# Rows of x asked for ahead of the f weights, pooling by running sums behind the scans, and another order of units and gates

## The diff under test

The first two tiles of x and the sample and meta rows are asked for before the f weights, whose cast now waits until the second tile has landed; the v cast no longer waits for the fourth tile. A Sigmoid activation on a small tile enters ScalarE's queue at once. The trailing sums over 8 and 16 tokens, which were 3 and 4 doubling additions, become a reduction of the history and one scan; pooling operations enter VectorE's queue 1.5 to 4.9 units behind their u unit. The units of v, u and q, which were v u v u v u v u q q q q, come as v v u v u v q q u q u q; the product of q with its decay enters 1.5 units later. The exponential of the last head and what follows it move back by a unit. The second four gb gates come after merges 0, 1, 3 and 5 instead of 0 to 3. The two halves of the first output tile are interleaved and have a bank each. The sample update does four heads in two operations instead of four, and its loads and steps are earlier.

```diff
+        def x_rows(g, t):
+            r0 = (g * 4 + t) * 128
+            return xp[r0:r0 + 128, :]
+
+        def x0load(t):
+            P.add("sp", lambda h: h.dma_start(out=x0[t], in_=x_rows(0, t)), writes=r_x0[t].bufs, dma=True)
+        x0load(0)
         P.add("sp", lambda h: h.dma_start(out=pk, in_=pack), writes=[b_pk], dma=True)
+        x0load(1)
...
-        load_block("f")
+        i_sp = xslot()
+        b_meta = Buf("meta")
+        P.add("sp", lambda h: h.dma_start(out=xr[i_sp][0:16, :], in_=xs), writes=r_x[i_sp].bufs, dma=True)
+        P.add("sp", lambda h: h.dma_start(out=xr[i_sp][16:32, :], in_=meta), writes=[b_meta], dma=True)
+        for t in (2, 3):
+            x0load(t)
+        P.add("pool", lambda h: h.dma_start(out=wblk[SLOT["f"]], in_=w_in[:, 1024:1536].rearrange("(k p) n -> p k n", p=128), max_dma_last_dim=4096),
+              reads=r_x0[1].bufs, writes=r_w[SLOT["f"]].bufs, dma=True)
...
+        P.add("act", lambda h: h.activation(out=st[:, 56:58], in_=eps, func=AF.Sigmoid), reads=[b_eps], writes=[b_st[7]])
...
-            ops = []
             w = WINDOWS[gg]
-            src, bsrc, off = u, bu, 0
-            k = 1
-            j = 0
-            while k < w:
-
-                dst, bd = ptmp[j], r_pt[j].bufs
-                lo = 16 + 2 * k - 1
-                ops.append(lambda dst=dst, bd=bd, lo=lo, src=src, bsrc=bsrc, off=off, k=k: tt(dst[:, lo - 16:528], src[:, lo - off:544 - off], src[:, lo - k - off:544 - k - off], ALU.add, bsrc, bd))
-                src, bsrc, off = dst, bd, 16
-                k *= 2
-                j ^= 1
-
-            def end():
-                P.add("dve", lambda h: h.scalar_tensor_tensor(out=poolT[:, gg, 0:512], in0=src[:, 32 - off:544 - off], scalar=1.0 / w, in1=u[:, 32:544], op0=ALU.mult, op1=ALU.subtract),
+            d0, b0_ = ptmp[0], r_pt[0].bufs
+            d1, b1_ = ptmp[1], r_pt[1].bufs
+            first, mid, end = [], [], []
+            if g > 0:
+                first.append(lambda: P.add("dve", lambda h: h.tensor_copy(out=u[:, 16:32], in_=hist[:, gg, :]), reads=[b_hist], writes=bu))
+            src, bsrc = (d0, b0_) if w == 2 else (d1, b1_)
+            if w == 2:
+                mid.append(lambda: tt(d0[:, 16:528], u[:, 32:544], u[:, 31:543], ALU.add, bu, b0_))
+            elif w == 4:
+                mid.append(lambda: tt(d0[:, 1:528], u[:, 17:544], u[:, 16:543], ALU.add, bu, b0_))
+                mid.append(lambda: tt(d1[:, 16:528], d0[:, 16:528], d0[:, 14:526], ALU.add, b0_, b1_))
+            else:
+
+                mid.append(lambda: P.add("dve", lambda h: h.tensor_reduce(out=d1[:, 15:16], in_=u[:, 32 - w:32], axis=mybir.AxisListType.X, op=ALU.add), reads=bu, writes=b1_))
+                mid.append(lambda: P.add("dve", lambda h: h.tensor_tensor_scan(out=d1[:, 16:528], data0=u[:, 32:544], data1=u[:, 32 - w:544 - w], initial=d1[:, 15:16], op0=ALU.add, op1=ALU.subtract),
+                                         reads=bu + b1_, writes=b1_))
+
+            def fin():
+                P.add("dve", lambda h: h.scalar_tensor_tensor(out=poolT[:, gg, 0:512], in0=src[:, 16:528], scalar=1.0 / w, in1=u[:, 32:544], op0=ALU.mult, op1=ALU.subtract),
                       reads=bsrc + bu, writes=[r_pool.bufs[gg]])
                 if g == 0:
                     P.add("dve", lambda h: h.tensor_copy(out=u_s[:, gg, :], in_=u[:, 0:16]), reads=bu, writes=[b_us])
                 P.add("dve", lambda h: h.tensor_copy(out=hist[:, gg, :], in_=u[:, 528:544]), reads=bu, writes=[b_hist])
-            ops.append(end)
-            if g > 0:
-                P.add("dve", lambda h: h.tensor_copy(out=u[:, 16:32], in_=hist[:, gg, :]), reads=[b_hist], writes=bu)
-            for n, op in enumerate(ops):
-                tl.later(0.35 * n, op)
+            a, b = ((4.9, 4.9), (3.4, 3.5), (1.5, 2.5), (3.2, 4.1))[gg]
+            for op in first + mid:
+                tl.later(a, op)
+            tl.later(b, fin)
...
-            for k in range(4):
-                P.add("dve", lambda h, k=k: h.scalar_tensor_tensor(out=ss[j][:, k, :], in0=ps[:, pv, k * 128:(k + 1) * 128], scalar=sk[:, k, b:b + 1], in1=ss[j][:, k, :], op0=ALU.mult, op1=ALU.add),
-                      reads=[b_ps[pv], b_sk] + r_ss[j].bufs, writes=r_ss[j].bufs)
+            pV = ps[:, pv, :].rearrange("p (h n) -> p h n", h=4)
+            tt(pV, pV, sk[:, :, b:b + 1].to_broadcast([128, 4, 128]), ALU.mult, [b_ps[pv], b_sk], [b_ps[pv]])
+            tt(ss[j], pV, ss[j], ALU.add, [b_ps[pv]] + r_ss[j].bufs, r_ss[j].bufs)
...
             def u_q(m):
                 def ev(o, b, v2):
                     act(v2(q32[:, m, dcol:544]), o, AF.Silu, b, [r_q.bufs[m]])
-                    prep_q(m)
+                    tl.later(1.5, lambda: prep_q(m))
...
-                pieces = [(0, 5, r_mT.bufs[0:5])] + [(k, k + 1, [r_mT.bufs[k]]) for k in range(5, 8)] if t == 0 else [(0, 8, r_mT.bufs)]
-                tm(lambda k: mT[:, k, c:c + rows], 8, lambda k: wo[:, k, half * 512:(half + 1) * 512], rows, ev, r_wo.bufs, pieces)
+                tm(lambda k: mT[:, k, c:c + rows], 8, lambda k: wo[:, k, half * 512:(half + 1) * 512], rows, ev, r_wo.bufs, [(0, 8, r_mT.bufs)])
+
+            def u_o0():
+
+                X, bX = xi[0]
+                b = banks(2)
+                for k0, k1 in ((0, 6), (6, 7), (7, 8)):
+                    for half in range(2):
+                        def mm(h, k0=k0, k1=k1, half=half):
+                            for k in range(k0, k1):
+                                i = h.matmul(ps[:, b + half, :], lhsT=mT[:, k, 0:128], rhs=wo[:, k, half * 512:(half + 1) * 512], start=(k == 0), stop=(k == 7))
+                            return i
+                        P.add("pe", mm, reads=r_mT.bufs[k0:k1] + r_wo.bufs, writes=[b_ps[b + half]])
+                for half in range(2):
+                    tt(X[:, half * 512:(half + 1) * 512], ps[:, b + half, :], X[:, half * 512:(half + 1) * 512], ALU.add, [b_ps[b + half]] + bX, bX)
...
-                    z = 23 + 3.1 * b
+                    z = 20.4 + 2.7 * b
                     b_ = 8 * (g - 1) + b
-                    A(z - 4, lambda b_=b_: sample_load(b_))
+                    A(z - 3.2, lambda b_=b_: sample_load(b_))
...
-            B(3, lambda: (prep_k(g, 2), prep_exp(g, 3), prep_D(g)))
-            B(4, lambda: prep_k(g, 3))
-            B(5, lambda: prep_E(g))
+            B(3, lambda: prep_k(g, 2))
+            B(4, lambda: prep_exp(g, 3))
+            B(5, lambda: (prep_k(g, 3), prep_D(g)))
+            B(6, lambda: prep_E(g))
...
-                z = 15.6 + e + 3.4 * t
+                z = 15.7 + e + 3.4 * t
...
-            for t in range(4):
-                U(lambda: u_v(t))
-                U(lambda: u_u(t))
             activate(r_q)
-            for m in range(4):
-                U(lambda: u_q(m))
+            for fn, i in ((u_v, 0), (u_v, 1), (u_u, 0), (u_v, 2), (u_u, 1), (u_v, 3), (u_q, 0), (u_q, 1), (u_u, 2), (u_q, 2), (u_u, 3), (u_q, 3)):
+                U(lambda: fn(i))
...
-                    U(lambda: u_gb(m + 4))
+                if m in (0, 1, 3, 5):
+                    U(lambda: u_gb({0: 4, 1: 5, 3: 6, 5: 7}[m]))
...
-                U(lambda: u_o(t, 0))
-                U(lambda: u_o(t, 1))
+                if t == 0:
+                    U(u_o0, 2.0)
+                else:
+                    U(lambda: u_o(t, 0))
+                    U(lambda: u_o(t, 1))
                 tl.later(1, lambda t=t: h2_a(t))
...
-        P.add("pool", lambda h: h.dma_start(out=wblk[SLOT["v"]], in_=w_in[:, 1536:2048].rearrange("(k p) n -> p k n", p=128), max_dma_last_dim=4096),
-              reads=r_x0[3].bufs, writes=r_w[SLOT["v"]].bufs, dma=True)
         m3 = mk(3)
+        load_block("v")
```

More of the change, by code:

```diff
@@ L896, in sample_finish2 @@
             act(obT[:, :, 512:528], psT[:, 4:8, 0:16], AF.Copy, [b_pT[1]], [r_ob.bufs[4]])
-        def x_rows(g, t):
-            r0 = (g * 4 + t) * 128
-            return xp[r0:r0 + 128, :]
         def group(g):
@@ L1128, in group @@
                 U(lambda: u_yb(m), 0.5)
-                if m < 4:
-                    U(lambda: u_gb(m + 4))
+                if m in (0, 1, 3, 5):
+                    U(lambda: u_gb({0: 4, 1: 5, 3: 6, 5: 7}[m]))
             nt = 5 if last else 4
@@ L1167, in load_h2_first @@
             load_h2(0)
[L1170 to L1178, removed]
         def mk(t):
             if t < 0:
-                return rms1(xr[i], r_x[i].bufs + [b_meta], 32, 4, hT[0][:, :, 0:32], r_hT[0].bufs[4], False, None, True)
+                return rms1(xr[i_sp], r_x[i_sp].bufs + [b_meta], 32, 4, hT[0][:, :, 0:32], r_hT[0].bufs[4], False, None, True)
             return rms1(x0[t], r_x0[t].bufs, 128, t, hT[0][:, :, 32 + 128 * t:160 + 128 * t], r_hT[0].bufs[t], False, (xn0[t], r_xn0[t].bufs[0]), True)
```

## What the kernel has to compute

```python
h = _rmsnorm(x, g_mix)
z = h @ w_in                                   # 1024 -> 4608
u, q, f, v, og, ga, gb = jnp.split(z, offs, axis=-1)
# branch A: trailing means over 2/4/8/16 tokens in 4 channel groups, minus the token
pooled = _pool_mix(u_cat, pos)
ya = einsum(pooled, w_pool) * pool_scale @ w_a
# branch B: gated linear recurrence, 4 heads, dk = dv = 128
fg = lb + (1.0 - lb) * jax.nn.sigmoid(f); kh = 1.0 - fg; gh = jnp.log(fg)
S, o = _hgrn_scan(S0, silu(q), kh, v, gh)
yb = (_rmsnorm(o, g_onorm) * silu(og)) @ w_b
m = sigmoid(ga) * ya + sigmoid(gb) * yb
x = x + m @ w_out
h2 = _rmsnorm(x, g_mlp)
x = x + jnp.square(jax.nn.relu(h2 @ w_up)) @ w_down     # d_ff 4096
y = _rmsnorm(x, g_final)
```

## Where the time went without the edit

| what | before |
|---|---|
| median of 3 runs (lowest to highest) | 994.69 us (994.2 to 999.44) |
| the profiled execution | 994.46 us, span 992.9 us on its slowest core |
| spans of the cores | 972.5 to 992.9 us, granted clock 0.956 to 0.986 |
| TensorE matmul (PE) | 910.5 us busy, 92% of the span |
| VectorE (DVE), ScalarE (ACT), GpSimd (POOL) | 43%, 36%, 12% |

### One profiled run, no edit

The page is one execution under the profiler, slowest core; times in us unless marked ns, Lnnn a source line. Parts: engine busy times, 40 slices in busy tenths (PEclk is TensorE's granted clock), DMA queues, the critical chain, the costliest instruction groups (busy, mean ns, idle before and its releaser), DMA issues.

```text
span 992.9 us, 15149 instructions; the slowest of 8 cores (972.5 to 992.9 us)
## 1 busy us (share of the span) xinstructions
PE 910.5 (92%) x5004; PEld 460.7 (46%) x5004; DVE 429.3 (43%) x738; ACT 359.4 (36%) x629; POOL 119.1 (12%) x190
## 2 busy tenths in 40 slices
PE   1788999699999898988999999999999999999995
PEld 1455654244343443434544444444444444588542
DVE  3464653735538355574454421344224422233122
ACT  2444525445235454364313331333123321333132
POOL 3011420014300144012430000000000000000000
PEclk9999999988888789999999999999999999999998
DMA  8999714044540337597869943240032002110011
GB/s 163 205 153 139 131 60 148 1 108 101 144 158 1 96 85 159 176 169 102 123 105 226 180 86 85 85 87 1 26 103 85 1 1 79 49 44 2 27 64 65
DMA packets 81481, 94.91 MB, mean 96 GB/s; under 512 B 27741, under 2 KB 62173, under 8 KB 81388
## 3 DMA queue, kind: packets, MB, share of 16 engines
q1 hardware_dynamic: 57420, 63.52, 21.8%
q0 software_dynamic: 23984, 30.41, 21.7%
HBM read 92.35 MB, written 26.11 MB: 119 GB/s over the span
## 4 chain that ended last, share of the span: by engine, by line
PE 75%; DVE 9%; issue 6%; ACT 5%; DMA 3%; POOL 2%; DVEq 0%; SPq 0%; ACTq 0%; POOLq 0%
PE ps L567 43%; PE ps L1278 19%; PE ps L579 8%; ACT arena L545 4%; DVE arena L548 3%; DMA arena<-xp 2%; DVE arena L648 1%; POOL arena L548 1%; DMA arena<-x1d 1%; DVE arena L668 1%; DVE arena L1289 1%; PE ps L724 0%; DVE arena L861 0%; PE ps L593 0%; PE ps L859 0%
## 5 line engine op out<-in xcount | busy, mean ns | idle before, releaser
L567 PE MATMUL ps<-arena 128*128 128x512 bf16 (+2 forms) x2720 | 514.9, 348 | 22.9 <-ACT arena L545 19.9
L567 PEld LDWEIGHTS ps<-arena 128*128 128x128 bf16 x2720 | 265.7, 100 | 244.0 <-issue 84.8
L545 ACT ACTIVATE arena<-ps 128x512 f32<-128x512 f32 (+7 forms) x328 | 191.1, 597 | 318.2 <-PE ps L567 235.3
L545 ACT ACTIVATE arena<-arena 128x1024 bf16<-128x1024 f32 (+7 forms) x233 | 153.2, 665 | 295.8 <-DVE arena L1289 89.5
L548 DVE TENSOR_TENSOR arena<-arena 128x512 bf16<-128x512 f32 (+6 forms) x242 | 166.8, 695 | 142.5 <-ACT arena L545 133.6
L1278 PE MATMUL ps<-arena 128*128 128x512 bf16 x1024 | 222.0, 379 | 0.0
L1278 PEld LDWEIGHTS ps<-arena 128*128 128x128 bf16 x1024 | 100.0, 98 | 121.4 <-issue 1.3
L548 DVE TENSOR_TENSOR arena<-ps,arena 128x512 f32<-128x512 f32 (+5 forms) x139 | 98.6, 718 | 123.6 <-PE ps L741 38.9
L579 PE MATMUL ps<-arena 128*128 128x512 bf16 (+2 forms) x544 | 135.9, 405 | 12.2 <-ACT arena L545 5.5
L579 PEld LDWEIGHTS ps<-arena 128*128 128x128 bf16 (+2 forms) x544 | 53.5, 102 | 87.2 <-issue 46.3
L1289 DVE SCALAR_TENSOR_TENSOR arena<-ps,arena 128x1024 f32<-128x1024 f32 (+2 forms) x18 | 22.0, 1223 | 153.9 <-PE ps L1278 86.6
(11 more groups left out here) (88 smaller groups left out, 220.9 us busy)
## 6 DMA issues: line engine op xcount, KB each, us to landing
arena<-xp SPq DMA_DIRECT2D x32, 512.0 KB, 5.4
arena<-w_in POOLq DMA_DIRECT2D x9, 1024.0 KB, 17.6
x1d<-arena SPq DMA_DIRECT2D x16, 512.0 KB, 3.9
arena<-w_up POOLq DMA_DIRECT2D x8, 1024.0 KB, 10.7
arena<-x1d SPq DMA_DIRECT2D x16, 512.0 KB, 3.9
y_p<-arena SPq DMA_DIRECT2D x15, 512.0 KB, 2.9
arena<-w_down POOLq DMA_DIRECT2D x5, 1024.0 KB, 23.2
h2d<-arena SPq DMA_DIRECT2D x16, 256.0 KB, 3.1
```

The source lines that it names most:

```text
L545: P.add("act", lambda h: h.activation(out=out, in_=in_, func=func, **kw), reads=reads, writes=writes)
L567: i = h.matmul(ps[:, bb, 0:m], lhsT=wfn(k), rhs=rfn(k, c, m), start=(k == 0), stop=(k == K - 1))
```

## Measured

The kernel now needs 5.6% less time.

The kernel takes 940.53 us (939.73 to 941.62) against 997.07 us (994.2 to 999.75) in the same comparison: ratio 0.9442, 95% interval 0.9403 to 0.9481, so 56.5 us less.

A forecast was written before the change was run, and what follows sets the result against it. TensorE was taken to bound the kernel, with its waits in the first 500 us to win back: 4 + 9 + 5 + 2 = 20 us, less 8 us for the clock, giving 982.5 us, between 970 and 993.

The forecast's parts named there:

- The end stays: Behind 500 us, where TensorE is busy 248.91 of 250 us, nothing changes.
- The start, 4 us: Up to the first f matmul: with x first, its tiles come some 5 us earlier, counted as 4 us gained.
- The waits, 9 + 5 + 2 us: In the groups: 9 of 11.9 us at first attention products, 5 of 19.9 for ScalarE evacuations; 2 of 4.5 at merges.
- The clock, 8 us off: In the first 500 us: a denser stage may hold the 0.81 clock for longer, giving back 8 us of the gain.

The follow-up runs named there:

- three short waits: The changed kernel with two GpSimd multiplications by one before the first attention product in each of groups 1 to 3: 950.25 us, ratio 0.9526 to the kernel before.

## Review

### Why the prediction was wrong

The prediction had 982.5 us, between 970 and 993; the kernel took 940.5.

**The main cause.** The new order and the new pooling together, put into the kernel before without the rest, brought 947.2 us, all but 6.7 of the 56.5 us gained. They take away the waits of TensorE at the first attention product of groups 1 to 3 (k times q of the group's first tile; 11.9 us before, none with both) and 10 us of its waits for ScalarE to empty the PSUM banks of the units (25.4 before, 15.5 after), and with the waits the falls of TensorE's clock behind them: on core 5, which had no stretch at 0.81, 31.8 us of idle time and 13.8 us of slower products are gone. Both parts are needed. On cores without the stretch, the order alone left 10.9 us of waits at the first attention products and spans of 960.2 to 962.4 us, the pooling alone 10.6 us and 970.3 to 973.1 us; the kernel before has 10.9 to 14.2 us and 972.5 to 982.8 us there, the kernel with both parts none and 941.8 to 945.8 us. The timeline of the kernel before shows what stands in the way (core 6, group 1, VectorE and ScalarE; start us, busy us, engine, line, operation [idle before]):

```profile
190.02 3.53 DVE L548 TENSOR_TENSOR arena<-arena 128x527 f32<-128x527 f32 x5
193.66 0.69 DVE L788 SCALAR_TENSOR_TENSOR arena<-arena 128x512 bf16<-128x512 f32 x1
194.27 0.17 DVE L792 COPY arena<-arena 128x16 f32<-128x16 f32 x1
194.34 1.29 DVE L548 TENSOR_TENSOR arena<-arena 128x512 f32<-128x512 f32 x2
...
195.12 0.63 ACT L545 ACTIVATE arena<-arena 128x512 bf16<-128x512 f32 x1 [6.57 <-DVE arena L548]
195.66 2.04 ACT L545 ACTIVATE arena<-ps 128x512 f32<-128x512 f32 x4
...
197.89 0.26 PE L724 MATMUL ps<-arena 128*64 128x128 bf16 x1 [4.66 <-ACT arena L545]
```

The additions of the widest pooling (four of the five in the first row) and its end stand on VectorE in front of the scaling of the state (in the last row of line 548). ScalarE, in order, stands for 6.57 us at the cast of that state, with four evacuations behind it, and TensorE, whose PSUM banks those evacuations free, stands for 4.66 us. After, the cast of the state comes in time, q is ahead of the last u, and the widest pooling, one scan of 1.28 us where four additions of 0.7 us stood, comes behind the first attention product (core 1, group 1):

```profile
184.72 0.63 ACT L561 ACTIVATE arena<-arena 128x512 bf16<-128x512 f32 x1 [2.12 <-DVE arena L794]
...
188.96 0.24 PE L740 MATMUL ps<-arena 128*64 128x128 bf16 x1
...
190.64 1.28 DVE L804 TENSOR_TENSOR_SCAN arena<-arena 128x512 f32<-128x512 f32 x1
```

**The end stays** (the prediction: nothing changes behind 500 us). Right: from the first up product to the end it is 450.9 us before and 451.7 after.

**The start, 4 us** (the prediction: with x asked for first, its tiles come earlier). It gave nothing: the first f matmul moved from 26.89 to 27.00 us. The tiles of x did come earlier; the fourth was squared at 12.63 us instead of 18.16. But the DMA that casts the f weights now waits in GpSimd's queue for the second tile, until 10.02 us, and the small operations of the first tile's RMSNorm stand behind it, at 11.12 us instead of 7.31. From there each tile of 128 rows takes 3.1 us on VectorE and TensorE in turn, and this chain, not the DMA, ends last. The prediction took the landing of x for the end of the chain.

**The waits, 9 + 5 + 2 us** (the first attention products, the units' waits for ScalarE, the merges). The mechanism was right and the size too small. On the slowest core the first attention products gave all 11.9 us; the waits of the units of line 567 for ScalarE fell by 5.4 us (19.9 to 14.5), as forecast, and those of line 579, which the prediction left out, by 4.5 us (5.5 to 1.0). At the merges nothing is left of the 2 us: the first output tile's 4.5 us of waits for VectorE are gone, and the units' own waits for it rose from 2.5 to 7.5. The whole idle time fell by 23.1 us there, where 20 were forecast with the start; that these are near is partly luck. The slowest core before was one of the four held at 0.81, which idled 80.8 to 82.4 us, and the four others, with faster products, idled 90.0 to 92.6 us: on core 5 the idle time fell by 31.8 us.

**The clock, 8 us off.** This is the step that failed, and its sign was wrong: 8 us were forecast to be lost to the clock, and 31.6 us were gained on the slowest core, 13.8 us on core 5. The prediction read the 0.81 of the kernel before as the price of a dense stage, and feared more of it. The changed kernel is denser in the four groups, and from 110 us to their end all eight cores show 1.00 in every window of 10 us. What the runs show in place of that price is that TensorE's clock falls behind its waits. With one wait of 5.6 us put back, the clock of a core was 0.50 (the level of 1.2 GHz) in the 5 us behind it, sixteen products took 6.09 instead of 3.63 us, and the kernel took 9.9 us more (the wait, these 2.5 us, and other waits on the slowest core). With three such waits put back it took 964.4 and 965.4 us where the clock did nothing else: 17.1 us of waits and 7.5 us of slower products. So on the cores read a wait was worth some 1.4 times its length in the profile. The Trainium skill says this in "TensorE: Matmul & The Clock Gate", Part 1: The HAM clock gate: the clock falls to 1.2 GHz behind idle time and comes back with work. The trace agrees, with 0.50 behind the wait.

**The stretch at 0.81.** Of the 56.5 us some 13 are the stretch (997.07 against the 984.4 us of executions without it). In the three traces that have it, it begins right behind a fall of the clock on all eight cores, near 200 us before the change, near 310 us with the order alone, near 110 us with the pooling alone, on one or two pairs of cores, and lasts some 160 us. A mean clock of 0.96 or less on at least two cores came in 23 of the 28 executions with clocks on record of the four kernels that wait long at every group (the kernel before, order alone, pooling alone, three long waits), and in 2 of 16 of the others (one each of order and pooling together and of three short waits). That is a link, not a proof: one wait put back set off none in four executions, the same traces have common falls with no stretch behind them (near 200 us with the order alone), and one of the two exceptions was a kernel without these waits. What sets it off stays open. Executions without a trace show more: a mean clock of 0.952 to 0.957 on cores 0 to 3, or on all eight; and single executions of five kernels, one of them without these waits, took 1021 to 1108 us with 0.82 to 0.93 on four cores or more.

### What to carry to other kernels

A wait of the engine that bounds the kernel can cost some 40% more than its length when its clock falls behind it (17.1 us of waits came with 7.5 us of slower products), so price a gap of TensorE by the granted clock in the windows behind it as well, and do not read a low clock as a sign of dense work before looking at what stood ahead of it. When a wait ends with one engine, follow that engine's queue to what it stood for itself: here a pooling that nobody was waiting for held VectorE, then ScalarE, then the PSUM banks. A transfer that waits for another in an engine's queue holds all that stands behind it, as the f cast on GpSimd did for 3.8 us with the first RMSNorm. And when two changes hold the same wait up, each alone can look worth little: here the order alone left 10.9 us of the wait, the pooling alone 10.6, both together none.

### What the runs showed of the hardware

Three waits of at most 2.4 us at the same place lowered the clock on some cores (0.83 over the 10 us behind two of them on core 1) and not on others (1.00 on core 2), in one execution. A wait of 5.6 us lowered it on all eight cores (0.66 or 0.67 over the 10 us from 190 us). The stretch at 0.81 held pairs of cores in the traces (0 and 1 with 6 and 7, or 2 and 3), not a die, and with the order alone it ended after some 160 us in a window in which TensorE was busy for 10.00 of 10 us.
